# Hybrid decoder step: on SyncE, loads of x and of w_ada's rows are issued before the stores of u

## The chip, the cores and the metric

The kernel runs on one core of a Trainium2 chip. A core has five engines that run at the same time, each with its own list of instructions: TensorE (PE in the profile; its weight loads are PEld), VectorE (DVE), ScalarE (ACT), GpSimd (POOL) and SyncE (SP). Here SyncE computes nothing: it waits on semaphores and issues DMA transfers, one after the other in the order of its program. ScalarE and GpSimd issue some transfers too. The metric is the device time of one execution in microseconds (us), lower is better.

## The reference

One layer of a decoder is computed for a prompt of 2048 tokens and for 8 samples of 8 tokens. Every token has 1024 channels. What matters here is the beginning of the layer:

```python
mod = silu(c) @ w_ada + b_ada                  # (9, 6 * 1024): one row for the prompt, 8 for the samples
sh1, sc1, g1, sh2, sc2, g2 = split(mod, 6)
h = rmsnorm(x, norm1_g) * (1 + sc1) + sh1      # (2048, 1024) for the prompt
u = h @ w_in                                   # (2048, 1024)
pool_out = pool_mixer(u[:, :512])              # windows of 2, 4, 8 and 16 tokens
ssm_out = ssm_mixer(u[:, 512:])                # a diagonal complex state per channel group
x = x + g1 * (concat(pool_out, ssm_out) @ w_out)
```

After it comes a hierarchical mixture of 16 experts and a last RMSNorm. The result holds the tokens of both groups and the new states of both mixers. Of `mod`, the first third (`sh1`, `sc1`) is needed at once, for `h`. The other two thirds (`g1`, `sh2`, `sc2`, `g2`) are needed later, but they are computed in the same stage, piece by piece.

## The kernel before

The program has stages: `front` (adaLN, the first norm, the input projection, the tables of the state space mixer), `middle` (the mixers, the output projection), then routing and experts. The change is in `front`, in the part that SyncE runs.

`front` goes over the prompt in four blocks b = 0 to 3 of 512 tokens. In each block TensorE makes eight products m = 0 to 7, each 24 matmuls that give 128 channels of u for 512 tokens (each product is split in a high and a low part, hence three matmuls in place of one). The products of the whole front stage follow each other on TensorE with small jobs between them:

- After each product with odd m TensorE runs `ada_second(n)`, n = 4b + (m - 1) / 2, so n = 0 to 15 over the stage: eight matmuls (line 576) with 128 rows of the second part of `w_ada`, which must lie in the buffer `raw2`. There is one such buffer of 1 MB. The load of n + 1 (line 366) waits until TensorE has done n (semaphore `ada2_mm`, line 365), and TensorE waits for the load.
- At m = 3 to 6 TensorE turns (transposes) the next block of x, two tiles at a time (`turn`, line 588). Before that ScalarE has to square the block (`norm`, line 764, issued after the copy of the product m = 1), and VectorE to scale it (`normalise`, line 1052). The block lies in `xraw`, of which there is one, 2 MB: the load of block b + 2 (`x_load`, line 401) waits until all eight tiles of block b + 1 have been turned (`t_done`), which is after the product m = 6 of block b.

ScalarE copies each product out of PSUM (`evac`) and counts it in `u_evac`. For m = 0 to 3 it goes to GpSimd's pooling. For m = 4 to 7 (line 790) it goes to the staging buffer `ust`, which has two halves, m odd and m even. From there SyncE stores it to the DRAM tensor `u_d` in eight transfers of 32 KB, one for each step of 8 tokens (line 449), and ScalarE may fill the half again once these have landed (`ust_out`). At the last block SyncE issues four of the eight and ScalarE the other four.

SyncE's order of work is written out as a loop over b and m. In each turn it waits for the copy m of block b (`u_evac`), and then issues what belongs there: the stores of u, the next load of `w_ada`, and at given places the stores of the mixer's tables (`vb_store`, `kk_store`, `cl_store`), the stores of the samples' rows (line 415), and, at m = 7, the load of a block of x. A wait on SyncE holds up everything behind it in this order. At the start of block 3 SyncE loads back nearly all of u (`fetch`, 3.2 MB).

The end of the stage: after the product m = 3 of block 3 VectorE builds a table of rotations (`rotations`, line 1092 and on), since the table lies where half of the weights lay, and only then the last chunk of a table (`cl_chunk`) that TensorE needs for `kk_product` (line 645) and all that comes after it.

Of the kernel before, what the change touches and what calls it, by code (L numbers as in the profile page):

```python
# [25 lines left out]
KD = D // P  # L26
# [9 lines left out]
NBLK = TP // BLK  # L36
# [138 lines left out]
ADA2_N = 4 * D // ADA2_W  # L175
# [3 lines left out]
def front(k, a, T, u_pool, u_d, mod_d, mix_d, vb_d, cl_d, kk_d, acc_d):  # L179
# [7 lines left out]
    with ExitStack() as st:  # L187
# [125 lines left out]
        with nc.Block() as block:  # L313

            @block.sync
            def _(sp):
# [44 lines left out]
                def ada_second(n):  # L361
                    j, t = divmod(n, KD)
                    c0 = 2 * D + j * ADA2_W
                    if n:
                        sp.wait_ge(s["ada2_mm"], n)
                    sp.dma_start(raw2[:], ada[t, :, c0:c0 + ADA2_W]).then_inc(raw2_in[n % 2], 16)

                def bias_second(j):
                    if j:
                        sp.wait_ge(s["a2_ev"], j)  # L370
                    for c in range(4):
                        c0 = 2 * D + j * ADA2_W + c * CW
                        sp.dma_start(b2[CR * c:CR * c + CR, :], a["b_ada"][:, c0:c0 + CW].broadcast_to([CR, CW])
                                     ).then_inc(s[f"b2_in{j % 2}"], 16)

                def mod_store(j):
                    sp.wait_ge(s["a2_ev"], j + 1)
                    for c in range(4):
                        c0 = 2 * D + j * ADA2_W + c * CW
                        sp.dma_start(mod_d[:, c0:c0 + CW], modA[CR * c:CR * c + ROWS, :]).then_inc(s[f"mod_out{j % 2}"], 16)  # L380

                def vb_store(c):
                    f = vb_fill(c)
                    sp.wait_ge(s["x_evac"], f + 1)
                    src = tst[:, f % 2, :].rearrange("p (i k n) -> p i k n", i=2, k=CP)
                    dst = vb_d if c < VB_KEEP else VB
                    sp.dma_start(dst[:, :, c * CP:(c + 1) * CP, :], src).then_inc(tst_out[f % 2], 16)

                def kk_store(c):
                    f = kk_fill(c)  # L390
                    sp.wait_ge(s["kk_add"], c + 1)
                    for i in range(4):
                        sp.dma_start(kk_d[:, 4 * c + i, :], tst[CR * i:CR * i + GH, f % 2, 0:P]).then_inc(tst_out[f % 2], 16)

                def cl_store(c):
                    sp.wait_ge(s["cl_ready"], c + 1)
                    sp.dma_start(cl_d[:, :, c * CP:(c + 1) * CP, :], CL[:]).then_inc(s["cl_out"], 16)

                def x_load(b):
                    sp.wait_ge(s["t_done"], 8 * b)  # L400
                    sp.dma_start(xraw[:], a["x_prompt"][0, b * BLK:(b + 1) * BLK, :]
                                 .rearrange("(j p) d -> p j d", p=P)).then_inc(s["x_in"], 16)

                def sample_rows():
                    sp.wait_ge(s["s_ev"], 1)
                    sp.dma_start(u_pool[:, BUF:BUF + TS].rearrange("(m p) n -> p m n", p=P),
                                 ust[:, 0, 0:QH * TS].rearrange("p (m n) -> p m n", m=QH)).then_inc(s["s_out"], 16)

                def sample_steps(n):

                    sp.wait_ge(s["s_ev"], 2)
                    for j in range(n * S_PART, min((n + 1) * S_PART, QH * STEP)):
                        q, i = divmod(j, STEP)
                        c0 = P + q * TS + i * NSEQ
                        sp.dma_start(u_v[i, q * GB:(q + 1) * GB, :, 0:NSEQ], tst[:, 0, c0:c0 + NSEQ]
                                     ).then_inc(s["st_out"], 16)

                def last_load(m):
                    gs = slice((m - QH) * GB, (m - QH + 1) * GB)
                    sp.wait_ge(ust_out[m % 2], 16 * STEP * (2 * (NBLK - 1) + (m - QH) // 2 + 1))  # L420
                    sp.wait_ge(s["u_last"], 16 * (m - QH + 1))
                    sp.dma_start(U[:, gs, NCH - CB:NCH], u_d[:, gs, NCH - CB:NCH]).then_inc(s["u_last"], 16)

                def fetch():

                    for u in range(2):
                        sp.wait_ge(ust_out[u], 16 * STEP * 2 * (NBLK - 1))
                    sp.wait_ge(s["st_out"], S_OUT)
                    sp.wait_ge(s["mm_done"], 8 * (NBLK - 1))
                    sp.wait_ge(s["t_done"], 8 * NBLK)  # L430
                    sp.wait_ge(s["xn_done"], NBLK)
                    c1 = NSEQ + (NBLK - 1) * CB
                    sp.dma_start(U[:, :, 0:c1], u_d[:, :, 0:c1]).then_inc(s["u_last"], 16)

                def fetch_vb():
                    sp.wait_ge(tst_out[1], 16 * VB_KEEP)
                    sp.dma_start(VB[:, :, 0:VB_KEEP * CP, :], vb_d[:, :, 0:VB_KEEP * CP, :]).then_inc(s["vb_out"], 16)
# [3 lines left out]
                x_load(1)  # L441
                for b in range(NBLK):
                    for m in range(KD):
                        sp.wait_ge(s["u_evac"], 8 * b + m + 1)
                        if m >= QH:
                            c0 = NSEQ + b * (BLK // STEP)
                            gs = slice((m - QH) * GB, (m - QH + 1) * GB)
                            for i in range(STEP if b + 1 < NBLK else STEP // 2):
                                sp.dma_start(u_v[i, gs, :, c0:c0 + CB],
                                             ust[:, m % 2, i * CB:(i + 1) * CB]).then_inc(ust_out[m % 2], 16)  # L450
                        if m % 2 and 4 * b + m // 2 + 1 < KD * ADA2_N:
                            ada_second(4 * b + m // 2 + 1)
                        if b + 1 == NBLK and m + 1 == KD:
                            cl_store(2 * b + 1)
                        if b + 1 == NBLK and m > QH:
                            last_load(m - 1)
                        if b == 0 and m == 2:
                            sample_rows()
                        if 8 * b + m in S_AT:
                            sample_steps(S_AT.index(8 * b + m))  # L460
                        if m == 0 and b + 1 == NBLK:
                            fetch()
                        if m == 4 and b + 1 == NBLK:
                            fetch_vb()
                        if m == 0 and b == 2:
                            mod_store(0)
                            bias_second(1)
                        if m == 1 and b >= 1:
                            kk_store(2 * b - 1)
                        if m == 3:  # L470
                            vb_store(2 * b)
                            cl_store(2 * b)
                        if m == 6:
                            if b + 1 == NBLK:
                                vb_store(NCK - 1)
                            else:
                                kk_store(2 * b)
                        if m == 7 and b + 1 < NBLK:
                            if b + 2 < NBLK:
                                x_load(b + 2)  # L480
                            vb_store(2 * b + 1)
                            cl_store(2 * b + 1)
                last_load(KD - 1)
# [2577 lines left out]
```

## Time and profile before

| | |
|---|---|
| median of 3 runs | 1165.83 us (1165.55 to 1166.08) |
| the profiled execution's own time | 1160.4 us |
| its span, first to last instruction | 1158.6 us |
| PE busy | 1066.9 us (92% of the span) |
| DVE, ACT, POOL busy | 768.8 us (66%), 508.1 us (44%), 312.6 us (27%) |
| SyncE's queue of transfers (q1) | 134009 packets, 167.28 MB, 45.3% of 16 DMA engines |
| products of the front stage | from 59 to 293 us of the span |

Busy time counts what an engine executes. For SyncE the trace shows the time that issuing a transfer took, which is not the time that the transfer took. A row of the timeline gives the start, the length, the engine, the line of the kernel, the operation with the tile it writes and those it reads, the count, and in brackets how long the engine sat idle before and what released it. In names of tiles the number is left out, so `front_raw` is `raw2` in rows of lines 366 and 576.

### The profile page before, as it was taken

How to read it: one execution, taken by the hardware profiler on the slowest of the kernel's cores; microseconds unless marked ns; L12 is line 12 of the kernel's file. 1: busy time of each engine (PE TensorE's matmuls, PEld its weight loads, DVE VectorE, ACT ScalarE, POOL GpSimd, SP SyncE). 2: the span in 40 equal slices, each digit the busy share in tenths (PEclk: the TensorE clock that was granted, in tenths of full speed). 3: DMA queues.
4: the chain of work that ended last, by engine and by line, in shares of the span. 5: the costliest groups of instructions: out<-in, count | busy, mean ns of one | idle time of the engine just before them, and what ended most of it. 6: DMA issues, size and time to landing. Idle time of an engine off the chain costs nothing. (4 is left out here: it accounts for less than half of the span.)

```text
span 1158.6 us, 17932 instructions
## 1 busy us (share of the span) xinstructions
PE 1066.9 (92%) x5393; PEld 802.9 (69%) x5394; DVE 768.8 (66%) x1260; ACT 508.1 (44%) x720; POOL 312.6 (27%) x370
## 2 busy tenths in 40 slices
PE   3799999999897989999999899999999999999992
PEld 3367766776465668787788556888888888888860
DVE  4467484758689954378887687655677555555375
ACT  5133141421332325346665253544656554444373
POOL 0045362625150000030000003333334333333244
PEclk9799999999999999999999999999999999999996
DMA  9933647578684459386565567897798777775597
GB/s 277 323 109 105 214 119 218 157 217 250 178 178 138 141 177 275 125 230 222 215 222 218 164 218 263 241 285 217 217 277 271 221 221 221 222 206 112 112 361 304
DMA packets 164404, 244.48 MB, mean 211 GB/s; under 512 B 64783, under 2 KB 121775, under 8 KB 160199
## 3 DMA queue, kind: packets, MB, share of 16 engines
q1 hardware_dynamic: 134009, 167.28, 45.3%
q0 software_dynamic: 17040, 57.87, 19.0%
q10 hardware_dynamic: 13302, 18.66, 4.7%
q8 instruction: 29, 0.48, 0.2%
q14 instruction: 24, 0.20, 0.1%
HBM read 169.10 MB, written 75.84 MB: 211 GB/s over the span
## 5 line engine op out<-in xcount | busy, mean ns | idle before, releaser
L126 PE MATMUL experts_psGU<-weights_we_hi,experts_x_hi 128*128 (+1 forms) x344 | 141.0, 410 | 1.2 <-DVE experts_x_lo L2706 1.0
L128 PE MATMUL experts_psGU<-weights_we_lo,experts_x_hi 128*128 (+1 forms) x344 | 136.1, 396 | 0.0
L127 PE MATMUL experts_psGU<-weights_we_hi,experts_x_lo 128*128 (+1 forms) x344 | 136.0, 395 | 0.0
L2532 POOL DMA_INDIRECT acc_d<-experts_o_sb,experts_to_col x40 | 68.6, 1715 | 209.8 <-DMA acc_d<-experts_o_sb,experts_to_col 101.7
L126 PE MATMUL front_psM<-front_hT_hi,front_w_hi 128*128 128x512 f32 x256 | 104.4, 408 | 0.8 <-DVE front_hT_lo L1060 0.8
L2725 DVE TENSOR_TENSOR experts_o_sb<-experts_psD,experts_g2r 128x1024 f32<-128x1024 f32 x43 | 52.6, 1224 | 74.5 <-PE experts_psD L128 74.5
L127 PE MATMUL front_psM<-front_hT_hi,front_w_lo 128*128 128x512 f32 x256 | 101.6, 397 | 0.0
L128 PE MATMUL front_psM<-front_hT_lo,front_w_hi 128*128 128x512 f32 x256 | 101.3, 396 | 0.0
L126 PEld LDWEIGHTS experts_psGU<-weights_we_hi,experts_x_hi 128*128 128x128 f32 x344 | 64.7, 188 | 19.4 <-issue 4.9
L128 PEld LDWEIGHTS experts_psGU<-weights_we_lo,experts_x_hi 128*128 128x128 f32 x344 | 64.7, 188 | 15.7
L2696 DVE TENSOR_TENSOR weights_we_lo<-weights_we_raw,weights_we_hi (+1 forms) x64 | 75.5, 1220 | 0.0
L127 PEld LDWEIGHTS experts_psGU<-weights_we_hi,experts_x_lo 128*128 128x128 f32 x344 | 64.8, 189 | 12.6
L126 PE MATMUL experts_psD<-weights_wd_hi,experts_hT_hi 128*128 x172 | 68.2, 397 | 0.3 <-issue 0.3
L127 PE MATMUL experts_psD<-weights_wd_hi,experts_hT_lo 128*128 x172 | 68.0, 395 | 0.0
L128 PE MATMUL experts_psD<-weights_wd_lo,experts_hT_hi 128*128 x172 | 68.0, 395 | 0.0
L2706 DVE TENSOR_TENSOR experts_x_lo<-experts_psX,experts_x_hi 128x1024 fp32r<-128x1024 f32 x42 | 51.4, 1224 | 13.5 <-ACT experts_x_hi L2596 9.5
L2608 ACT CAST experts_hT_hi<-experts_psHT 128x256 fp32r<-128x256 f32 x43 | 16.0, 372 | 98.1 <-PE experts_psHT L2889 98.1
L126 PE MATMUL middle_psO<-front_wp_hi,front_mp_hi 128*128 128x512 f32 (+1 forms) x136 | 55.3, 407 | 3.6 <-PEq L313 1.8
L126 PE MATMUL middle_psO<-middle_ws_hi,middle_m_hi 128*128 128x512 f32 (+1 forms) x136 | 55.9, 411 | 2.6 <-DVE middle_m_lo L1916 2.6
L126 PEld LDWEIGHTS front_psM<-front_hT_hi,front_w_hi 128*128 128x128 f32 x256 | 48.5, 189 | 14.1 <-DVE front_hT_lo L1060 1.9
L128 PEld LDWEIGHTS front_psM<-front_hT_lo,front_w_hi 128*128 128x128 f32 x256 | 48.3, 189 | 11.4
L2587 ACT CAST weights_we_hi<-weights_we_raw x56 | 55.6, 1042 | 0.0
(545 smaller groups left out, 2493.1 us busy)
## 6 DMA issues: line engine op xcount, KB each, us to landing
front_raw<-in_w_ada SPq DMA_DIRECT2D x24, 1024.0 KB, 14.5
weights_we_raw<-in_exp_w_gate SPq DMA_DIRECT2D x16, 1024.0 KB
weights_we_raw<-in_exp_w_up SPq DMA_DIRECT2D x16, 1024.0 KB
weights_wd_raw<-in_exp_w_down SPq DMA_DIRECT2D x16, 1024.0 KB
front_xraw<-in_x_prompt SPq DMA_DIRECT2D x4, 2048.0 KB, 11.9
part_d<-middle_ev ACTq DMA_DIRECT2D x16, 512.0 KB, 3.9
middle_xt<-in_x_prompt SPq DMA_DIRECT2D x16, 512.0 KB, 4.8
middle_part<-part_d SPq DMA_DIRECT2D x16, 512.0 KB, 5.3
```

Of the source, the lines that this page charges most:

```text
L126: pe.matmul(out, l_hi, r_hi, start=start, stop=False)
L127: pe.matmul(out, l_lo, r_hi, start=False, stop=False)
L128: return pe.matmul(out, l_hi, r_lo, start=False, stop=stop)
L2532: pool.indirect_dma_start(acc_d, bass.IndirectOffsetOnAxis(tc[:, u, :], 0), osb[:, u, :], None, compute_op=ALU.add).then_inc(added, 16)
L2587: act.copy(w_hi[:, u, q, :], wraw[:, u, q, :]).then_inc(whi, 1)
L2608: act.copy(t_hi[:], psH[:].rearrange("p (k n) -> p k n", k=FQ)).then_inc(hthi, 1)
L2696: dve.tensor_tensor(w_lo[:, u, q, :], wraw[:, u, q, :], w_hi[:, u, q, :].bitcast(F32), ALU.subtract).then_inc(wlo, 1)
L2706: dve.tensor_tensor(x_lo[:, u], psX[:].rearrange("p (k n) -> p k n", k=KD), x_hi[:, u].bitcast(F32), ALU.subtract).then_inc(xlo, 1)
L2725: dve.tensor_tensor(osb[:, u, :] if to is None else to, psD[:], g2r[:, u, :], ALU.mult).then_inc(oev, 1)
```

## The change

Two pieces of SyncE's loop move. The load of `w_ada`'s next rows, issued at odd m, now comes before the stores of u of the same m instead of behind them. The load of x's block b + 2 now comes ahead of the wait for the copy m = 7, instead of behind that copy's stores and behind the load of `w_ada`. All waits stay as they are, and no instruction is added or taken away.

```diff
                 for b in range(NBLK):
                     for m in range(KD):
+                        if m == KD - 1 and b + 2 < NBLK:
+                            x_load(b + 2)
                         sp.wait_ge(s["u_evac"], 8 * b + m + 1)
+                        if m % 2 and 4 * b + m // 2 + 1 < KD * ADA2_N:
+                            ada_second(4 * b + m // 2 + 1)
                         if m >= QH:
                             c0 = NSEQ + b * (BLK // STEP)
                             gs = slice((m - QH) * GB, (m - QH + 1) * GB)
                             for i in range(STEP if b + 1 < NBLK else STEP // 2):
                                 sp.dma_start(u_v[i, gs, :, c0:c0 + CB],
                                              ust[:, m % 2, i * CB:(i + 1) * CB]).then_inc(ust_out[m % 2], 16)
-                        if m % 2 and 4 * b + m // 2 + 1 < KD * ADA2_N:
-                            ada_second(4 * b + m // 2 + 1)
...
                         if m == 7 and b + 1 < NBLK:
-                            if b + 2 < NBLK:
-                                x_load(b + 2)
                             vb_store(2 * b + 1)
                             cl_store(2 * b + 1)
```

On TensorE, VectorE, ScalarE and GpSimd the order of instructions is the same in both kernels. On SyncE, from m = 4 to m = 7 of block 1 (the same rows stand at block 0, and without the load of x at block 2), the kernel before has:

```order
54 L449 DMA u_d<-front_ust_77 8x16x64 x16
55 L366 DMA front_raw2_79<-in_w_ada 128x2048
56 L449 DMA u_d<-front_ust_77 8x16x64 x8
57 L393 DMA kk_d<-front_tst_84 16x128 x4
58 L449 DMA u_d<-front_ust_77 8x16x64 x8
59 L366 DMA front_raw2_79<-in_w_ada 128x2048
60 L401 DMA front_xraw_59<-in_x_prompt 128x4x1024
61 L387 DMA vb_d<-front_tst_84 256x1x256
62 L397 DMA cl_d<-front_CLst_85 256x1x288
```

Row 54 holds the stores of m = 4 and m = 5, row 56 those of m = 6, row 58 those of m = 7. In the changed kernel the same place on SyncE reads:

```order
54 L453 DMA u_d<-front_ust_77 8x16x64 x8
55 L366 DMA front_raw2_79<-in_w_ada 128x2048
56 L453 DMA u_d<-front_ust_77 8x16x64 x16
57 L393 DMA kk_d<-front_tst_84 16x128 x4
58 L401 DMA front_xraw_59<-in_x_prompt 128x4x1024
59 L366 DMA front_raw2_79<-in_w_ada 128x2048
60 L453 DMA u_d<-front_ust_77 8x16x64 x8
61 L387 DMA vb_d<-front_tst_84 256x1x256
62 L397 DMA cl_d<-front_CLst_85 256x1x288
```

The load in row 55 has moved past the eight stores of m = 5. The load of `w_ada` and the load of x have both moved past the eight stores of m = 7, and they have changed places: x now stands ahead of `w_ada`.

## Rows read from the trace of the kernel before

**Rows 1.** Waits of PE, 126 to 266 us: total us, times, longest.
```profile
PE front_psA L576 <- DMA front_raw<-in_w_ada: 2.8, 2, 2.4
PE front_psT L588 <- DVE front_xraw L1052: 2.2, 1, 2.2
```
**Rows 2.** Timeline of PE, blocks 0 to 3: ada_second (L576) and one turn (L588).
```profile
124.64 1.07 PE L576 MATMUL front_psA<-front_raw,front_cT 128*32 128x512 f32 x8
...
137.59 1.06 PE L576 MATMUL front_psA<-front_raw,front_cT 128*32 128x512 f32 x8
...
153.59 1.09 PE L588 MATMUL front_psT<-all_ident,front_xraw 128*128 128x128 f32 x8 [2.17 <-DVE front_xraw L1052]
...
167.38 1.07 PE L576 MATMUL front_psA<-front_raw,front_cT 128*32 128x512 f32 x8
...
184.36 1.07 PE L576 MATMUL front_psA<-front_raw,front_cT 128*32 128x512 f32 x8 [2.40 <-DMA front_raw<-in_w_ada]
...
252.75 1.06 PE L576 MATMUL front_psA<-front_raw,front_cT 128*32 128x512 f32 x8 [0.36 <-DMA front_raw<-in_w_ada]
```
**Rows 3.** Timeline of DVE and PE, end of the front stage.
```profile
265.63 0.18 DVE L1092 COPY front_E<-tables_ph 128x16 f32<-128x16 f32 x1 [5.07 <-PE front_psM L128]
...
298.67 0.86 PE L645 MATMUL front_psX<-front_CLst,front_Bb 64*16 64x128 f32 x16 [4.41 <-DVEq L1029]
```
**Rows 4.** Timeline of SP (issue times), blocks 0 to 2.
```profile
124.27 2.15 SPq L393 DMA_DIRECT2D kk_d<-front_tst  x4
126.47 4.87 SPq L449 DMA_DIRECT2D u_d<-front_ust  x8
131.39 0.46 SPq L366 DMA_DIRECT2D front_raw<-in_w_ada  x1
131.89 0.44 SPq L401 DMA_DIRECT2D front_xraw<-in_x_prompt  x1
132.37 0.56 SPq L387 DMA_DIRECT2D vb_d<-front_tst  x1
...
161.41 14.33 SPq L449 DMA_DIRECT2D u_d<-front_ust  x16
175.78 1.30 SPq L366 DMA_DIRECT2D front_raw<-in_w_ada  x1
...
184.18 1.85 SPq L393 DMA_DIRECT2D kk_d<-front_tst  x4
...
191.16 0.46 SPq L366 DMA_DIRECT2D front_raw<-in_w_ada  x1
191.66 0.43 SPq L401 DMA_DIRECT2D front_xraw<-in_x_prompt  x1
...
246.04 0.46 SPq L366 DMA_DIRECT2D front_raw<-in_w_ada  x1
```
**Rows 5.** Timeline of ACT and DVE: the norm of a block, one copy of u.
```profile
137.69 0.59 ACT L784 COPY front_zu<-front_psM 128x512 f32<-128x512 f32 x1 [5.02 <-PE front_psM L128]
144.41 1.06 ACT L764 ACTIVATE front_junk<-front_xraw 128x1024 bf16<-128x1024 f32 x1 [6.12 <-DMA front_xraw<-in_x_prompt]
...
149.79 3.75 DVE L1052 TENSOR_SCALAR front_xraw<-front_xraw,front_ss 128x1024 f32<-128x1024 f32 x4
...
168.75 1.09 ACT L790 COPY front_ust<-front_psM 128x512 f32<-128x512 f32 x1
...
208.28 2.74 DVE L1052 TENSOR_SCALAR front_xraw<-front_xraw,front_ss 128x1024 f32<-128x1024 f32 x4
```
**Rows 6.** Landing: the three loads of x, then vb's store of 132.37 (last number).
```profile
DMA to landing us min/median/max: 7.8/11.2/12.5
...
vb_d<-front_tst SPq DMA_DIRECT2D x1, 256.0 KB, 12.7
```
**Rows 7.** Windows: us and busy of PE, PEld, DVE, ACT, POOL; clock, DMA share, GB/s.
```profile
126.00:132.00 6.00, 6.00 (x37) 4.73 (x26) 5.28 (x41) 0.27 (x1) 0.00 (x0) 1.00 0.19 43
132.00:140.00 8.00, 8.00 (x41) 5.62 (x40) 3.72 (x10) 1.17 (x2) 6.23 (x8) 1.00 0.94 329
```

## The prediction

> **What bounds the kernel now.** I looked first for the stretch that the change can touch, blocks 0 to 3 of the front stage, and asked whether TensorE has any idle time there, since it is the busiest engine. The view of waits for TensorE from block 1 to the end of the product m = 3 of block 3 has two entries [rows 1]: 2.8 us for the loads of `w_ada` and 2.2 us for the scaled x. That is all that can be won in this stretch; the rest is products back to back.
>
> The timeline of TensorE says where they lie [rows 2]. In block 1 at m = 3 it stood 2.17 us before the first turn of block 2. In block 1 at m = 7 it stood 2.40 us for the rows of `w_ada`. In block 3 at m = 1 it stood 0.36 us for the same. Sum: 2.17 + 2.40 + 0.36 = 4.93 us.
>
> Then I asked whether a shorter TensorE is a shorter stage. The first instruction of VectorE's rotations had been idle for 5.07 us and was released by a product, the one of m = 3 in block 3; 33.0 us later (298.67 - 265.63) TensorE was itself idle for 4.41 us, waiting for VectorE's last table chunk [rows 3]. So the chain of the stage is TensorE up to 265.6 us, VectorE after it. What is won on TensorE before 265.6 us starts the rotations earlier and is passed on; what is won after it falls into the 4.41 us and is worth nothing. A stall at m = 3 of block 3 stands behind the product in question and doesn't count.
>
> Last, SyncE's issue times [rows 4]. Eight stores of u take 4.87 us to issue, 0.61 us each, and while they are issued the DMA engines are nearly idle: a share of 0.19 at 43 GB/s from 126 to 132 us [rows 7]. The loads stand behind this issuing, while the engines that move data have little to do.
>
> **The change part by part.** No instruction is added or removed, so the whole effect is when transfers are issued and what they queue behind.
>
> *`w_ada`'s load at m = 5, ahead of eight stores.* In block 1 this load was issued at 175.78 us, right behind 16 stores that took 14.33 us from 161.41 [rows 4]. Its own condition is met when TensorE has done the piece before, 167.38 + 1.07 = 168.45 us, and its place in the loop waits for the copy of m = 5, which ended at 168.75 + 1.09 = 169.84 us [rows 2, 5]. So it is issued at about 169.9 us, 5.9 us earlier. It landed at 184.36, 8.6 us after its issue; with the same 8.6 us it lands at 178.5 us, and TensorE asks at 184.36 - 2.40 = 181.96. The stall goes, with 3.5 us left over. When the earlier stall goes too, TensorE asks 2.2 us earlier, and the load is issued earlier by about as much. Gain 2.40 us. In blocks 0 and 2 there was no stall there, gain 0.
>
> *`w_ada`'s load at m = 7 of block 2, ahead of eight stores.* There is no load of x in this block. It was issued at 246.04 and TensorE stood 0.36 us for it; it moves forward by eight stores, 4.9 us. Gain 0.36 us.
>
> *The load of x, ahead of eight stores and of `w_ada`'s load.* In block 0 its place is now behind `kk_store`, which ends at 124.27 + 2.15 = 126.42 us [rows 4]. All tiles of the block before have been turned by then, so it is issued at 126.5 instead of 131.89, 5.4 us earlier. It landed 12.5 us after its issue, the largest of the three loads of x [rows 6], at 144.4, and ScalarE's first square started at that moment after 6.12 us of waiting [rows 5]. Even with 12.5 us again it lands at 139.0. The square can't begin before the copy of m = 1 ends, 137.69 + 0.59 = 138.28 us. From the square's start to the end of VectorE's scaling took 149.79 + 3.75 - 144.41 = 9.13 us, so x is ready at 147.4 to 148.1, and TensorE asks for it at 153.59 - 2.17 = 151.4. The stall of 2.17 us goes with over 3 us to spare. In block 1 the same load moves from 191.66 to the end of `kk_store`, 184.18 + 1.85 = 186.0 or earlier; there was no stall on x in block 2. Gain 2.17 us.
>
> *`w_ada`'s load at m = 7 of blocks 0 and 1, now behind x.* This is the price. Before, it was issued at 131.39, ahead of x, and TensorE asked for it at 137.59 and did not wait [rows 2, 4]: it landed within 6.2 us. Now it is issued at 126.9, 4.5 us earlier, but 2 MB of x lie ahead of it in the same queue. From the issue of x at 126.5 TensorE leaves the pair of loads 137.59 - 126.5 = 11.1 us. What does the pair take? No row shows it in this order, so by bounds. Below: 3 MB (3.15 million bytes) at the 329 GB/s of 132 to 140 us [rows 7] are 9.6 us, no stall. Above: in block 0 the pair took, with `w_ada` first, 131.89 + 12.5 - 131.39 = 13.0 us, a stall of 1.9 us. Between them: in block 1 it took 191.66 + 11.2 - 191.16 = 11.7 us, and x alone at the start took 7.8 us, one and a half times which is 11.7 us. I take 11.7 us, a stall of 0.6 us. Block 1 has the same layout, TensorE asks 12.95 us after its piece at m = 7 in both (137.59 - 124.64), so the same again: 1.2 us for the two, with 0 and 3.8 us as ends.
>
> That the order in the queue matters at all is read from landings: vb's store, an eighth of x in size and issued 0.5 us behind it, took 12.7 us and so landed at 145.1 us, after x at 144.4 [rows 4, 6]. The Trainium skill, page DMA: Bandwidth & Descriptors, section Queues, rings and completion order, says that each DMA engine consumes descriptors in ring order. That rule speaks against this change, since it sets 1 MB that is wanted first behind 2 MB that are wanted later, and this trace agrees with it. If transfers of one queue shared the engines evenly instead, the load of `w_ada` would be through when each had moved 1 MB, about as long as x alone, 7.8 us, and the sum would be 4.93 us of gain without the 1.2. The same page's section Anatomy of one DMA gives 2.0 us plus bytes over 436 GB/s (fitted on GpSimd's path): an estimate of 9.2 us for the pair, no stall, the same 4.93. For x alone it gives 6.8 us, where the trace has 7.8, so the measurement decides.
>
> *The stores of u, now behind loads.* Their half of `ust` is wanted two copies later: for m = 5 by the copy of m = 7, some 13 us on, for m = 7 by the next block's m = 5, over 40 us on. Their issue moves by one load, 0.46 us, and by the landing of 1 MB. Cost 0; the cover is those 13 us, and beyond it each us would be one on TensorE. The stores and `kk_store` ahead of x don't move. `fetch` in block 3 waits for the stores of block 2 and may start 0.5 us later; what it delays stands behind the rotations' start.
>
> *VectorE's rotations* run beside GpSimd's pooling, and the two shift against each other by a little. How that changes their 33.0 us no row shows; the nearest is the same four instructions of `normalise`, 3.75 us in one block and 2.74 in the next [rows 5]. I take 0 and keep 1.0 us either way.
>
> Sum: 4.93 - 1.2 = 3.7 us. The profiled execution took 1160.4 us (span 1158.6 and 1.8 around it), so it would take 1156.7. The median of the runs, 1165.83 us, is 5.4 us above it; I take the same difference from that: 1162.1 us.
>
> **The rivals.**
>
> *The loads of `w_ada` become the bound (slower).* The place is TensorE's `ada_second` at m = 1 of blocks 1 and 2. If the pair takes longer than 11.1 us, every us is a stall, twice. The gain is eaten at 11.1 + 4.93 / 2 = 13.6 us, and it is slower beyond. For it: the eight stores of u, vb's and cl's stores are issued while the pair is under way, and the pair in block 0 took 13.0. Against it: these small transfers lie behind the pair, in the two cases seen the pair had the same followers, closer behind. At 15 us: 2 x 3.9 - 4.93 = 2.9 us slower, 1168.7 us.
>
> *Half eaten.* The pair takes 13.0 us as in block 0: 3.8 us of new stall, 1.1 us left, 1164.7 us: no change that can be told.
>
> *No new stall, and the rotations shorter.* The pair takes under 11.1 us, and GpSimd's work lies a little earlier against VectorE's: 4.93 + 1.0 = 5.9 us, 1159.9 us.
>
> *The change does not reach the chain.* x lands earlier but ScalarE takes it up no earlier, or SyncE is held by `kk_store` so that x leaves as late as now. Against it: ScalarE had waited 6.12 us for x alone. Then only 2.76 of the 4.93 us are won and 1.2 are paid: 1.6 us, 1164.3 us.
>
> **How the numbers follow.** The forecast, with 0 to 1 us of stall at each of the two places, has 0.62. The rival without a new stall and with shorter rotations has 0.12. The half eaten one has 0.13 and the one that doesn't reach the chain 0.05. The slower one has 0.08. This measurement can tell 0.2% from no change, 2.3 us. The forecast itself runs from 4.93 down to 2.9 us of gain, less or more 1.0 for the rotations, so some 0.04 of its chance fall under 2.3 us. Faster: 0.58 + 0.12 = 0.70. Same: 0.04 + 0.13 + 0.05 and 0.01 of the slower one at its edge, 0.23. Slower: 0.07. The range goes from 1159.9 (4.93 and 1.0) to 1165.2 us (1.1 of gain, half a us of rotations against it).
>
> **What would show it right or wrong.** In the trace after, TensorE should have no idle time before the first turn in block 1, none before `ada_second` at m = 7 of block 1 and at m = 1 of block 3. `ada_second` at m = 1 of blocks 1 and 2 should show idle time of about 0.6 us each, put down to the load of `w_ada`; 2 us or more there would make the rival right. SyncE should issue x about 1.8 us after TensorE's piece at m = 7. ScalarE's square should follow the copy of m = 1 at once. The rotations should start at 261.9 us instead of 265.63, and last as long. The prediction is wrong if the rotations start earlier and the end does not, or if copies of u wait for their stores to land.

## The result and the profile after

The changed kernel takes 1155.7 us (median of 10 runs), the kernel before in the same comparison 1165.11 us. The ratio is 0.993, with a 95% interval of 0.9909 to 0.9952: 5.6 to 10.6 us less. One of the ten executions of the changed kernel took 2131 us, for a reason that no trace shows, and the ratio leaves it out. The prediction, 1162.1 us with a range of 1159.9 to 1165.2, had the sign, but the change wins more than twice the 3.7 us that it said, and the measured time lies below the range.

The two profiled executions differ by less: 1160.4 and 1156.0 us (spans 1158.6 and 1154.2). So 4.4 us of the gain stand in these two traces, and the other half has to be looked for elsewhere. First, what these traces show.

The waits of TensorE in the changed kernel, over the stretch of [rows 1], have one entry left, and it starts after the product m = 3 of block 3:

```profile
PE front_psA L576 <- DMA front_raw<-in_w_ada: 1.6, 1, 1.6
```

The timeline of TensorE, for [rows 2]. The first turn of block 1 (151.45) and `ada_second` at m = 7 of block 1 (179.75), at m = 1 of block 2 (192.69) and at m = 1 of block 3 (247.70) have no bracket any more, and neither has the one at m = 1 of block 1 (137.68), which now stands behind x:

```profile
137.68 1.06 PE L576 MATMUL front_psA<-front_raw,front_cT 128*32 128x512 f32 x8
...
151.45 1.09 PE L588 MATMUL front_psT<-all_ident,front_xraw 128*128 128x128 f32 x8
...
179.75 1.06 PE L576 MATMUL front_psA<-front_raw,front_cT 128*32 128x512 f32 x8
...
192.69 1.07 PE L576 MATMUL front_psA<-front_raw,front_cT 128*32 128x512 f32 x8
...
247.70 1.07 PE L576 MATMUL front_psA<-front_raw,front_cT 128*32 128x512 f32 x8
...
262.12 1.07 PE L576 MATMUL front_psA<-front_raw,front_cT 128*32 128x512 f32 x8 [1.57 <-DMA front_raw<-in_w_ada]
```

SyncE's issue times, for [rows 4]. x leaves 1.9 us after the start of TensorE's piece at m = 7 of block 0 (124.73) and 1.5 us after that of block 1 (179.75), and w_ada's load of m = 5 right behind TensorE's piece. The eight stores behind the pair of loads now take 8.7 to 8.9 us to issue, not 4.9, and nobody waits for them:

```profile
124.34 2.22 SPq L393 DMA_DIRECT2D kk_d<-front_tst  x4
126.61 0.42 SPq L401 DMA_DIRECT2D front_xraw<-in_x_prompt  x1
127.14 0.44 SPq L366 DMA_DIRECT2D front_raw<-in_w_ada  x1
127.62 8.72 SPq L453 DMA_DIRECT2D u_d<-front_ust  x8
...
166.46 0.36 SPq L366 DMA_DIRECT2D front_raw<-in_w_ada  x1
...
181.27 0.42 SPq L401 DMA_DIRECT2D front_xraw<-in_x_prompt  x1
```

What the DMA engines do meanwhile, for [rows 6, 7] (the landing of the three loads of x, then the window with clock, DMA share and GB/s at its end). Every load of x lands after 7.9 us, and while the stores are issued the share is 0.71 where it was 0.19:

```profile
DMA to landing us min/median/max: 7.9/7.9/7.9
...
126.00:132.00 6.00, 6.00 (x41) 4.71 (x30) 5.28 (x42) 0.27 (x1) 0.00 (x0) 1.00 0.71 236
```

ScalarE and VectorE, for [rows 5]: the square begins as soon as the copy is done, and VectorE's scaling ends at 146.4 us, 5 us before the turn.

```profile
138.27 1.06 ACT L764 ACTIVATE front_junk<-front_xraw 128x1024 bf16<-128x1024 f32 x1
...
143.65 2.75 DVE L1052 TENSOR_SCALAR front_xraw<-front_xraw,front_ss 128x1024 f32<-128x1024 f32 x4
```

The end of the stage, for [rows 3]: the rotations begin 5.05 us earlier (265.63 - 260.58), and TensorE's wait for the last table chunk ends 33.2 us behind their start (293.82 - 260.58), against 33.0 before.

```profile
260.58 0.18 DVE L1092 COPY front_E<-tables_ph 128x16 f32<-128x16 f32 x1 [6.64 <-PE front_psM L128]
...
293.82 1.05 PE L645 MATMUL front_psX<-front_CLst,front_Bb 64*16 64x128 f32 x16 [4.30 <-DVEq L1029]
```

So within the two traces the change did what was said, without the 1.2 us of new stalls. The rest of the measured gain is not in them. The execution of the kernel before that was profiled was 5 us quicker than the median of its runs.

### The profile page after: what moved, and what is told of

Same layout as the page of the kernel before. It is cut to its first block and busy times, and to the rows that moved or that the text cites. A ratio compares the mean times of both kernels' runs of the same rounds, so it can differ in the third digit from the quotient of the medians.

```text
span 1154.2 us, 17939 instructions
## 1 busy us (share of the span) xinstructions
PE 1067.6 (92%) x5393; PEld 802.5 (70%) x5394; DVE 766.5 (66%) x1260; ACT 507.8 (44%) x720; POOL 309.0 (27%) x370
## 5 line engine op out<-in xcount | busy, mean ns | idle before, releaser
L2706 DVE TENSOR_TENSOR experts_x_lo<-experts_psX,experts_x_hi 128x1024 fp32r<-128x1024 f32 x42 | 51.4, 1224 | 15.3 <-ACT experts_x_hi L2596 13.6
```

The costliest lines, as they stand in the source:

```text
L2706: dve.tensor_tensor(x_lo[:, u], psX[:].rearrange("p (k n) -> p k n", k=KD), x_hi[:, u].bitcast(F32), ALU.subtract).then_inc(xlo, 1)
```

## The experiments

### E1: a second profile of the kernel before

No edit. 

> The kernel before, unchanged, for a second profile of it. The changed kernel took 8 to 9 us less in the timed runs, but only 4.4 us less between the two profiled executions (1160.4 and 1156.0), because the profiled execution of the kernel before was 5 us quicker than the median of its runs. Theory A: in most executions TensorE stands longer for the late loads in blocks 1 to 3 than the 4.93 us of that profile; a profile near 1165 us then shows 9 to 10 us of idle time there, one near 1160 us about 5, one near 1157 us about 1 to 2. Rival B: the idle time there is 4.9 us in every execution, and what differs from execution to execution lies in another stage or in the clock.

The profiled execution took 1162.4 us (median 1164.8, ratio 0.9989, 0.9966 to 1.0012). The timeline of TensorE in this second profile:

```profile
153.46 1.09 PE L588 MATMUL front_psT<-all_ident,front_xraw 128*128 128x128 f32 x8 [1.77 <-DVE front_xraw L1052]
...
184.08 1.07 PE L576 MATMUL front_psA<-front_raw,front_cT 128*32 128x512 f32 x8 [2.26 <-DMA front_raw<-in_w_ada]
...
267.23 1.07 PE L576 MATMUL front_psA<-front_raw,front_cT 128*32 128x512 f32 x8 [2.31 <-DMA front_raw<-in_w_ada]
...
297.89 0.63 PE L645 MATMUL front_psX<-front_CLst,front_Bb 64*16 64x128 f32 x16 [3.25 <-DVEq L1029]
...
313.45 2.03 PE L749 MATMUL front_psT<-front_U,front_VB 128*64 128x264 f32 x8 [4.10 <-DMA front_U<-u_d]
315.26 1.81 PE L749 MATMUL front_psM<-front_U,front_VB 128*64 128x264 f32 x8
```

Theory A falls: before the product m = 3 of block 3 TensorE stands 1.77 + 2.26 = 4.03 us, less than in the first profile. Rival B is right that the difference lies elsewhere, and the trace shows where. The 16 state space products (line 749) need the last chunk of U at the 13th, and here TensorE waits 4.10 us for it. In the first profile that wait was the 0.55 us of the last of these rows, and the prediction passed over it:

```profile
299.46 2.03 PE L749 MATMUL front_psT<-front_U,front_VB 128*64 128x264 f32 x8
301.28 1.59 PE L749 MATMUL front_psM<-front_U,front_VB 128*64 128x264 f32 x8
...
312.31 1.11 PE L749 MATMUL front_psT<-front_U,front_VB 128*64 128x264 f32 x8 [0.55 <-DMA front_U<-u_d]
```

The chunk itself came only 1.1 us later in E1 (313.45 against 312.31). The rest of the difference is that TensorE was there 2.4 us earlier (309.35 against 311.76): it had the table 0.8 us earlier, and it ran the products behind the table in 1.06 us each, where two of them took 2.03 and 1.59 us in the first profile.

After the wait of 4.10 us two products take 2.03 and 1.81 us where the others take 1.06. The granted clock of that stretch is 0.79 in the mean, so a part of it ran at the lower of the two levels, 2.4 and 1.2 GHz (the last two numbers are the DMA's):

```profile
312.00:320.00 8.00, 6.55 (x35) 3.61 (x36) 2.79 (x10) 2.86 (x8) 0.00 (x0) 0.79 0.03 6
```

The last chunk of U is made of the products m = 7 of block 3: copy, eight stores, load. So it follows the products on TensorE. It follows VectorE's rotations too: in SyncE's order the last two loads of U (line 422) stand behind the store of the last table chunk (line 397), which waits for VectorE. In the first profile, and then in E1, SyncE issues the stores of m = 7, that table's store and the two loads at these times:

```profile
294.42 2.54 SPq L449 DMA_DIRECT2D u_d<-front_ust  x4
298.55 0.56 SPq L397 DMA_DIRECT2D cl_d<-front_CLst  x1
299.21 3.79 SPq L422 DMA_DIRECT2D front_U<-u_d  x2
...
294.81 2.51 SPq L449 DMA_DIRECT2D u_d<-front_ust  x4
297.77 0.56 SPq L397 DMA_DIRECT2D cl_d<-front_CLst  x1
298.44 4.03 SPq L422 DMA_DIRECT2D front_U<-u_d  x2
```

SyncE stood 1.6 us for the table in the first profile and 0.4 us in E1. The last load left at 302.6 and 302.1 us; it is the slowest of the four loads of line 422 (the last number; first profile, then E1):

```profile
DMA to landing us min/median/max: 3.4/5.7/9.6
...
DMA to landing us min/median/max: 3.6/5.6/11.3
```

The next runs were made to test what this load waits for; here are the profiles up to E7 side by side, in us. "Stalls" is TensorE's idle time for x and w_ada from block 1 on, n = 13 included. "Wait for table" is SyncE's at line 397, "last load" runs from the issue of the last load of U to its landing.

| kernel | stalls | copy of m = 7 ends | product 13 starts | copy to product 13 | wait for U | wait for table | last load |
|---|---|---|---|---|---|---|---|
| before, first profile | 6.19 | 294.39 | 312.31 | 17.9 | 0.55 | 1.6 | 9.6 |
| before, E1 | 6.34 | 294.78 | 313.45 | 18.7 | 4.10 | 0.4 | 11.3 |
| changed | 1.57 | 289.65 | 308.05 | 18.4 | 0 | 1.5 | 9.8 |
| E2, w_ada only | 1.51 | 289.92 | 308.36 | 18.4 | 0 | 1.5 | 9.7 |
| E3, x only | 8.57 | 300.03 | 319.09 | 19.1 | 4.23 | 0 | 11.4 |
| E4, pair swapped | 11.96 | 305.16 | 323.44 | 18.3 | 5.08 | 0 | 8.8 |
| E5, before, w_out late | 6.55 | 294.64 | 309.69 | 15.1 | 0 | 0 | at most 5.0 |
| E6, before, U behind n = 13 | 4.30 | 290.39 | 309.18 | 18.8 | 0 | 2.5 | 9.6 |
| E7, changed, table early | 4.18 | 294.24 | 311.22 | 17.0 | 3.98 | 0 | 7.7 |

TensorE waits about 4 us or more for U where the stores of m = 7 are so late that SyncE hardly waits for the table. Where SyncE waits 1.5 us or more for it, the table holds TensorE as well, and the wait for U is at most 0.55 us. Only E5 is different, since its last load is quick. The profiles of E5 and E6 run some 2 us early from the first `ada_second` on (74.54 and 74.19 us, 76.2 to 76.6 in the others), which their edits don't touch; with them lengths can be compared, and times can't.

### E2 and E3: one half of the change alone

E2 keeps only the first of the moved pieces, E3 only the second:

```diff
E2                       sp.wait_ge(s["u_evac"], 8 * b + m + 1)
+                        if m % 2 and 4 * b + m // 2 + 1 < KD * ADA2_N:
+                            ada_second(4 * b + m // 2 + 1)
E3                   for m in range(KD):
+                        if m == KD - 1 and b + 2 < NBLK:
+                            x_load(b + 2)
```

> Only w_ada's loads are issued ahead of the stores of u; the load of x stays at the end of m = 7. Theory: the two stalls have one cause, loads held behind the issue of 16 or 8 stores, and the load of x is also freed of the 1 MB that lay just ahead of it, so it lands about 9 us after its issue at 132.4 us, at 141.4, before the 142.2 us at which TensorE would begin to wait. Nearly the whole gain, ratio 0.993 to 0.996. Rival: x needs its own move, the 2.2 us before the first turn of block 1 stay, ratio 0.996 to 0.998.

> Only the load of x is moved; w_ada's loads stay behind the stores of u. Theory: the 2.2 us on x go, the 2.4 us at m = 7 of block 1 stay, and at m = 1 of blocks 1 and 2 the load of w_ada, issued at 132 us as before and with x largely moved by then, just makes it (0 to 1 us each). Ratio 0.996 to 0.999. Rival: w_ada behind x and the stores is late by 2 us or more at both places, ratio 1.000 to 1.003.

E2: 1154.6 us, ratio 0.9918 (0.9899 to 0.9936). The whole gain is there without moving x, at the theory's best or above, and the rival is out. The load of x is issued at 132.32 us, nearly as late as before, but lands 9.1 us later and not 12.5; w_ada's 1 MB left 5 us ahead of it and not 0.5.

E3: 1167.8 us, ratio 1.0033 (1.0015 to 1.005), slower. The rival of its expectation is right: w_ada's load is over 2 us late in both places. TensorE's timeline in E3, m = 1 of blocks 1 and 2:

```profile
140.50 1.06 PE L576 MATMUL front_psA<-front_raw,front_cT 128*32 128x512 f32 x8 [2.69 <-DMA front_raw<-in_w_ada]
...
199.12 1.07 PE L576 MATMUL front_psA<-front_raw,front_cT 128*32 128x512 f32 x8 [2.78 <-DMA front_raw<-in_w_ada]
```

The stores behind x take longer to issue, so w_ada's load leaves at 134.4 us and not at 131.4. The wait for x is gone and the one at m = 7 of block 1 is down to 0.68 us, but these two new ones cost more.

### E4: what a pair of loads takes with x first

```diff
+                        if m == 7 and b + 2 < NBLK:
+                            x_load(b + 2)
                         if m % 2 and 4 * b + m // 2 + 1 < KD * ADA2_N:
                             ada_second(4 * b + m // 2 + 1)
...
-                            if b + 2 < NBLK:
-                                x_load(b + 2)
```

> Nothing is moved past the stores of u; only the two loads at m = 7 change places, x ahead of w_ada. It measures what a pair of loads takes with x first, the term of the prediction that was put at 11.7 us. Theory (the queue moves transfers in the order of issue): w_ada lands 10.5 to 11 us after x is issued at 131.4 us, TensorE asks at 137.6, so it stands 4.5 us at m = 1 of block 1 and as much in block 2, against 0 to 1 us won on x: 1.006 to 1.009. Rival (transfers of a queue share the engines evenly): w_ada lands after about 7 us, under 1 us of stall each, 0.998 to 1.001.

1173.5 us, ratio 1.0083 (1.006 to 1.0106). SyncE issues x at 131.59 us, and TensorE begins when w_ada has landed:

```profile
142.71 1.68 PE L576 MATMUL front_psA<-front_raw,front_cT 128*32 128x512 f32 x8 [4.85 <-DMA front_raw<-in_w_ada]
...
204.19 1.72 PE L576 MATMUL front_psA<-front_raw,front_cT 128*32 128x512 f32 x8 [4.71 <-DMA front_raw<-in_w_ada]
```

The pair takes 142.71 - 131.59 = 11.1 us in block 0 and 204.19 - 193.28 = 10.9 us in block 1, close to the 10.5 to 11 of the theory, and the order in the queue decides who stands. That agrees with the rule of the Trainium skill that the prediction weighed (DMA: Bandwidth & Descriptors, Queues, rings and completion order): each DMA engine consumes descriptors in ring order. In the changed kernel TensorE leaves the pair 11.1 us (137.68 - 126.61) and 11.4 us (192.69 - 181.27) and doesn't wait, so it has landed by then; by how much earlier no row shows.

### E5 and E6: the wait for the last chunk of U

Both are the kernel before, with one edit at the end of the stage. E5 holds back GpSimd's loads of w_out, E6 issues the load of U one product later:

```diff
E5                   pool.wait_ge(ust_out[u], 16 * STEP * 2 * NBLK)
+                pool.wait_ge(s["u_last"], 16 * (1 + QH))
E6
-                        if m == 0 and b + 1 == NBLK:
+                        if m == 1 and b + 1 == NBLK:
                             fetch()
```

> The kernel before, and GpSimd's two loads of w_out (1 MB each) wait until the last chunk of U has landed. In the second profile of the kernel before TensorE stood 4.1 us for that last chunk (0.55 us in the first), in the two slower kernels 4.2 and 5.1 us, in the two faster ones not at all. Theory C: this wait is the second half of what the change saves, in a typical run it is 4 us or more, and it comes from the last loads of U sharing the DMA engines with the 2 MB of w_out issued beside them. Then this kernel loses the wait without touching the loads of x and w_ada: ratio 0.995 to 0.997. Rival: the wait comes from U being issued late, w_out is innocent or becomes late itself: 0.999 to 1.003.

> The kernel before, and the 3.2 MB load of U in block 3 is issued at m = 1 behind w_ada's load n = 13, so that TensorE no longer stands for n = 13 at m = 3 (1.26 and 2.31 us in the two profiles). That stall lies behind the product which releases the rotations. The prediction said that nothing behind it is worth anything. Theory C says it is: the copies and stores of m = 7 come earlier by it, and with them the last chunk of U, so the wait for it shrinks by 1 to 2.3 us: ratio 0.998 to 0.999. As predicted: 1.000.

E5: 1158.3 us, ratio 0.9951 (0.9929 to 0.9974). E6: 1159.5 us, ratio 0.9968 (0.995 to 0.9987). E5 is in the band of theory C, and E6 wins more than its band gave. In E5 the loads of x and w_ada are as late as before (6.55 us of stalls in the table), yet the last chunk of U lands before 307.34 us, when it releases GpSimd's loads, and TensorE doesn't wait for it at 309.69. The last load of U, issued at 302.3 us, took at most 5.0 us. In the other profiles of the table GpSimd issues w_out 0.8 to 2.9 us ahead of that load, and it takes 7.7 to 11.4 us. The second line is the landing of the four loads of line 422:

```profile
307.34 1.55 POOL L555 DMA_DIRECT2D front_wp_raw<-in_w_out  x2 [7.52 <-DMA front_U<-u_d]
...
DMA to landing us min/median/max: 4.2/4.4/6.5
```

E6 changes nothing before the rotations start, and of the stalls only that for n = 13 is gone. By the prediction that is worth nothing. It is worth 0.3% (0.1 to 0.5). The copy of m = 7 ends 216.2 us after the first `ada_second`, where the two profiles of the kernel before have 218.2 and 218.3. SyncE has the stores of m = 7 behind it 2.5 us before the table is there, so the last load of U follows the table: TensorE waits longer for the table and not at all for U.

```profile
295.55 1.05 PE L645 MATMUL front_psX<-front_CLst,front_Bb 64*16 64x128 f32 x16 [5.31 <-DVEq L1029]
...
309.18 1.11 PE L749 MATMUL front_psT<-front_U,front_VB 128*64 128x264 f32 x8
```

That all of E6's gain comes this way is not shown: some 3.7 us are more than the stall of 1.26 or 2.31 us, and the edit also moves 3.2 MB of loads.

### E7 and E8: the other chain at the end, and all together

E7 is the changed kernel with VectorE's last table chunk made inside the rotations. E8 adds the edits of E5 and E6:

```diff
                                  E[:, 1, :, c0:c0 + w], bc[0], bc[1], t)
+                        if j == LOG_CH - 3:
+                            cl_chunk(NCK - 1)
...
                     kk_diag(2 * b)
-                    cl_chunk(2 * b + 1)
+                    if b + 1 < NBLK:
+                        cl_chunk(2 * b + 1)
```

> The changed kernel, and VectorE makes the last table chunk (cl_chunk 7) inside the rotations instead of behind them, so that TensorE need not stand 4.3 us for it. If VectorE's chain is the only bound at the end of the changed kernel's front stage, two pairs of the state space products move forward and the rest follow VectorE's copies: 2 to 4 us less, 0.989 to 0.991 of the kernel before. If the last chunk of U is a bound of equal length (it landed 0.5 us before it was asked for), the products then wait for it and the gain is under 1 us: 0.992 to 0.993.

> The changed kernel with all three: last table chunk early, w_out after the last chunk of U, the load of U behind w_ada's n = 13. If both chains bound the end of the stage, only this one takes it all: 0.987 to 0.990 of the kernel before. If w_out's loads, now later, become what the fold at the end waits for, it is no better than the changed kernel: 0.992 to 0.994.

E7: 1153.4 us, ratio 0.9913 (0.9888 to 0.9938), between the two bands of its expectation. E8: 1151.7 us, ratio 0.9898 (0.9872 to 0.9924), in the band of its first theory and the lowest of all, though its interval overlaps the changed kernel's. E7 alone is not told from the changed kernel. Its profiled execution, with 1159.6 us the slowest of its six, is the one trace in which the prediction's price shows. The load of x took 10.9 us in block 1, w_ada came late behind it (195.35 - 182.00 = 13.35 us for the pair), and the last chunk of U followed:

```profile
195.35 1.06 PE L576 MATMUL front_psA<-front_raw,front_cT 128*32 128x512 f32 x8 [2.24 <-DMA front_raw<-in_w_ada]
...
311.22 2.02 PE L749 MATMUL front_psT<-front_U,front_VB 128*64 128x264 f32 x8 [3.98 <-DMA front_U<-u_d]
```

In E8 TensorE waits neither for the table nor for U, but for VectorE, which must finish the rotations before it can copy products out:

```profile
293.65 1.11 PE L750 MATMUL front_psT<-front_U,front_VB 128*64 128x264 f32 x8 [3.99 <-DVE front_H L1109]
```

### E9 and E10: the same microseconds, and the best version without x

E9 is the changed kernel with E5's edit, E10 is E2 with the three edits of E8.

> The changed kernel, and w_out's loads wait for the last chunk of U, as in the run that did this to the kernel before and won 0.5%. Theory C: what that run won and the second half of what the change wins are the same microseconds, TensorE's wait for the last chunk of U. Then there is hardly anything left to win here: 0.991 to 0.994 of the kernel before, against 0.993 for the change alone. Rival: the two are separate gains and add up, 0.987 to 0.989.

> Only w_ada's loads ahead of the stores (x stays behind them), with the last table chunk early, w_out late and the load of U late. Compared with the run of all three on the changed kernel (0.990) it tells whether x's move is worth anything in the best version. Theory: no, and since w_ada's load never stands behind x, no execution loses 2 us there: 0.987 to 0.990, with a narrower spread. Rival: x comes too late again when TensorE is quicker: 0.991 to 0.993.

E9: 1154.6 us, ratio 0.9909 (0.9882 to 0.9935), at the edge of theory C's band. Of the 0.5% that the edit won on the kernel before, some 0.2% show a second time (0.993 to 0.9909), which is within the noise. So theory C is likely; it is not shown, since the interval's lower end reaches what the rival gave. E10: 1153.1 us, ratio 0.9899 (0.9874 to 0.9924), the same as E8: x's move is worth nothing that these runs can tell in the best version. Its spread is not narrower than E8's (1151.0 to 1155.9 against 1149.2 to 1155.0), so that part of the theory isn't borne out.

## Why the prediction was wrong in size

**What held.** The three stalls, 2.17, 2.40 and 0.36 us, were the right places and are all gone. Issue times, the early square and the untouched stores came as said, and the rotations start 5.05 us earlier, where 3.7 were said, since the price below was not paid. Between the two profiled executions the gain was put at 3.7 us and is 4.4.

**The step that failed** is in the first part: "what is won after it falls into the 4.41 us and is worth nothing", and the chain drawn from it, TensorE up to 265.6 us and VectorE after it. The stage has a second end, the last chunk of U. Its last load stands behind the stores of m = 7, so behind TensorE up to m = 7, and behind the store of VectorE's table, and then it shares the DMA engines with 2 MB of w_out: it takes 7.7 to 11.4 us with w_out issued ahead of it, at most 5.0 without (E5). Where TensorE waited for it, the 13th product began 17.0 to 19.1 us after the copy of m = 7. In the first profile the wait for U was 0.55 us and so looked like nothing; in E1 it is 4.10 us. E5 only takes w_out out of the way and wins 0.5%, so most executions of the kernel before lose more to this wait than the first profile shows. The stall for n = 13 at m = 3 of block 3, which the prediction dismissed, lies ahead of m = 7 and counts on this second end. E6 takes that stall away and wins 0.3%, where the prediction has nothing.

So the profile that the prediction went by showed one end of the stage and nearly hid the other. Against E1, VectorE's chain alone passes on 4.1 us: the last table product starts at 293.82 and not at 297.89. The next stage begins 7.1 us earlier (its first product, E1 and then the changed kernel):

```profile
327.76 0.47 PE L126 MATMUL middle_psO<-front_wp_hi,front_mp_hi 128*128 128x512 f32 x1 [1.83 <-PEq L313]
...
320.66 0.47 PE L126 MATMUL middle_psO<-front_wp_hi,front_mp_hi 128*128 128x512 f32 x1 [1.82 <-PEq L313]
```

The other 3.0 us are the wait for U and the two slow products behind it, which are gone, less what the slow products behind the table cost the changed kernel. The span is 6.4 us shorter (1160.6 - 1154.2), where against the first profile it is 4.4. The last load of U leaves 4.3 us earlier (302.1 - 297.8) and lands in 9.8 us instead of 11.3. Whether the change is what makes it quicker is not shown, since the first profile of the kernel before has 9.6.

**The step from the profile to the median** failed with it. The prediction added 5.4 us to carry the sum from the profiled execution to the median, as if both executions had the same waits. The kernel before has executions from 1156.5 to 1170 us, and a sum of waits from one of the quicker ones leaves out what the others lose. Both profiles of it lie below its median, and the last 2 to 3 us between E1 (1162.4) and the median (1165) were not seen in any trace. That they are the same wait is likely by E5, which has a median of 1158.3, but not shown.

**The mis-sized term** is the price of x ahead of w_ada, 0.6 us twice. The pair takes 11.1 and 10.9 us (E4), not 11.7, and TensorE leaves it 11.1 and 11.4: no stall in the changed kernel's trace. It shows in E7's trace (2.24 us), a kernel with the same loads. It would have been avoided by leaving x where it was, as in E2.

**The rivals.** "No new stall, and the rotations shorter" came nearest, but for another reason than it gave: the rotations did not get shorter. The slower one needed a pair of 13.6 us in both blocks; the longest that a trace shows is the 13.35 us of E7, in one.

## What to carry to other kernels

When a late load holds an engine, look for what that engine makes late in turn, up to the end of the stage: a wait of half a microsecond in one profile can be the end of a second chain that is as long as the first. Before a sum of waits is carried from one profile to the median, a second profile tells which waits stay the same. A wait of another engine's is slack only if every chain that follows from the waiting engine has it too. Loads that are wanted soon belong ahead of a run of small stores, and among themselves in the order in which they are wanted.

## What was not expected of the hardware

Issuing eight small stores behind 3 MB of loads took 8.7 us against 4.9 us when the engines were nearly idle. And a wait of TensorE can be followed by slow products: in the changed kernel the idle 4.30 us ahead of the last table product were followed by a stretch with a granted clock of 0.51, nearly all at the lower of the two levels, and the first three state space products took 1.8 to 2.0 us in place of 1.06:

```profile
295.00:300.00 5.00, 5.00 (x24) 2.70 (x24) 1.30 (x3) 0.76 (x2) 3.48 (x6) 0.51 0.70 183
```

Not every such wait has this price: behind the 3.25 us of E1 the products took 1.06 to 1.11 us. And in the changed kernel it costs little, since the last chunk of U, issued at 297.8 and landed 9.8 us later, came only about 0.5 us before the 13th product (308.05). In E1 the two slow products stand behind the wait for U, and their 1.7 us go into the time.
